# A two-layer hybrid decoder step: gate rows moved into another recurrence, rotary embedding done in the projection's copies, branch steps spread out, wide mask matmuls

## The diff under test

Five things change. (1) mLSTM's gate rows: their VectorE steps are cut into seven groups that stand behind the steps of GLA's state recurrence, and ACT's parts stand behind the keys' copies and the GLA outputs. r_reset is loaded with the first constants. (2) Rotary embedding: the matmul with rot goes. For the 8 query and key blocks the copy out of PSUM becomes four VectorE steps: a stream shuffle that swaps the two halves of the rotated rows, a product with cos, one with sin (which carries the sign), and the sum. cos and sin are multiplied with rB once a layer and are loaded before the fifth attention chunk. (3) GLA's gates: both halves are worked on in one go, with g_v as a second buffer. (4) The branches' steps are split into squares, factors, scaling, high and low parts that stand at several places; lambda is made early in the layer; the spread queries come in the third turn of attention; pieces are put between short matmuls and the counts of pieces change. (5) The mask of a tile of the mLSTM is one matmul of 4 x 128 columns, and in attention one of 256 columns instead of 128 for the first three query blocks.

```diff
 # load queue
+                    sp.dma_start(r_reset[:, :], c["rreset"]).then_inc(s.rreset_in, 16)
...
                     load_loop(sp, "ml", 12, lambda j: KD, lambda i, j: win[:, :, bass.ds(COL_ML + 4 * P * i + P * j, P)])
+                    load_df(3)
+                    sp.wait_ge(s.ml_rows, 2)
+                    sp.dma_start(at(o["m_prompt"]).rearrange("o b h -> h (o b)"), r_m[:, SEQ - 1:SEQ]).then_inc(s.mstore, 16)
+                    sp.dma_start(at(o["m_sample"]).rearrange("o b h -> h (o b)"),
+                                 r_m[:, SEQ + DEC_SEQ - 1:T:DEC_SEQ]).then_inc(s.mstore, 16)
+                    load_df(1)
                     sp.wait_ge(s.g_s, NCH + DEC_BATCH)
...
-                    load_df(4)
-                    sp.wait_ge(s.bn_l, 1)
-                    sp.dma_start(r_reset[:, :], c["rreset"]).then_inc(s.rreset_in, 16)
                     sp.wait_ge(s.tok_copied, TOK["mv"] + 5)
...
-                    load_df(12 - 4)
-                    sp.wait_ge(s.ml_rows, 4)
+                    sp.wait_ge(s.bn_mul, 1)
+                    sp.dma_start(d_cos[:, :], c["cos"]).then_inc(s.trig_in, 16)
+                    sp.dma_start(d_sin[:, :], c["sin"]).then_inc(s.trig_in, 16)
+                    load_df.rest()
 # gla_pe
                     for m in range(2):
                         if m:
-                            fill(4)
-                            pe.wait_ge(s.gz_min, 2)
-                            pe.wait_ge(s.gz_abs, 1)
+                            pe.wait_ge(s.tok_copied, TOK["gv"] + 5)
...
-                    fill(14)
+                    fill(13)
                     pe.wait_ge(s.g_kd, 1)
...
-                        fill(2)
+                        fill(3)
...
                     for b in range(DEC_BATCH):
+                        if b in (2, 6):
+                            fill(1)
...
+                    fill_next(1)
                     pe.wait_ge(s.out_taken, OUT["ml"] + 12)
                     to_tokens_pe(pe, TOK["mv"], [mvf[:, m, :] for m in range(4)])
+                    fill_next(1)
 # gla_dve: order of the end of the gate chain, then one group of row steps behind each state
+                    step(dve.tensor_tensor(g_kg[:, :, :], A[:, 2:4, :], g_kg[:, :, :], ALU.mult))
+                    dve.wait_ge(s.g_e, 4)
+                    dve.tensor_tensor(A[:, 2:4, :], A[:, 2:4, :], g_v[:, :, :], ALU.mult).then_inc(s.g_kd, 1)
                     taken()
...
                         if n == 0:
                             dve.tensor_copy(g_S[:, 0, :, :], ps).then_inc(s.g_s, 1)
+                            rows_cumulated()
                             continue
...
+                        if n == 1:
+                            rows_inputs()
+                        elif n == 2:
+                            rows_maximum()
+                        elif n == 3:
+                            rows_maximum_sample()
+                        elif n == 4:
+                            rows_states()
+                        elif n == 5:
+                            rows_decays(0, SEQ, PT, P, 0)
+                        elif n == 6:
+                            rows_decays(SEQ, T, DEC_BATCH, DEC_SEQ, PT)
 # mlstm_dve
-                        take(dve, OUT["df"] + n, C[:, n, :] if n < 8 else dvf[:, n - 8, :])
+                        if n >= 8:
+                            take(dve, OUT["df"] + n, dvf[:, n - 8, :])
+                            return
+                        out, f = OUT["df"] + n, DK ** -0.5 if n < 4 else 1.0
+                        dve.wait_ge(s.chunk_done, out + 1)
+                        step(dve.stream_shuffle(halves(d_t1[:, :]), out2(out % 2), turned_rows))
+                        step(dve.scalar_tensor_tensor(out=halves(C[:, n, :]), in0=out2(out % 2), scalar=f,
+                                                      in1=halves(d_cos[:, :]), op0=ALU.mult, op1=ALU.mult))
+                        dve.sem_inc(s.out_taken, 1)
+                        step(dve.scalar_tensor_tensor(out=d_t1[:, :], in0=d_t1[:, :], scalar=f, in1=d_sin[:, :],
+                                                      op0=ALU.mult, op1=ALU.mult))
+                        step(dve.tensor_tensor(C[:, n, :], C[:, n, :], d_t1[:, :], ALU.add))
+                        dve.sem_inc(s.rope_done, 1)
...
-                    branch_dve(dve, step, 0, A[:, 4:8, :], taken)
+                    branch_gated(dve, 0, A[:, 4:8, :])
...
+                    dve.wait_ge(s.trig_in, 32)
+                    step(dve.tensor_tensor(d_cos[:, :], d_cos[:, :], rB[:, :], ALU.mult))
+                    step(dve.scalar_tensor_tensor(out=d_sin[:, :], in0=d_sin[:, :], scalar=rsign[:, 0:1], in1=rB[:, :],
+                                                  op0=ALU.mult, op1=ALU.mult))
                     taken()
+                    for q in range(2):
+                        branch_scaled(dve, 0, q)
                     taken()
                     dve.wait_ge(s.ml_col_ps, 1)
 # mlstm_pe
-                    fill(12)
+                    fill(1)
+                    pe.wait_ge(s.bn_ln, HEADS)
                     pe.wait_ge(s.ml_ex, 1)
...
-                    fill(4)
+                    fill(2)
                     pe.wait_ge(s.ml_wi, 2)
...
+                        pe.matmul(M[0:n, 0, 0:HEADS * n].rearrange("p (h t) -> p h t", h=HEADS), eye[0:n, 0:n],
+                                  mask[:, :].unsqueeze(1).to_broadcast([n, HEADS, n]), start=True, stop=False, skip_group_check=True)
                         for hd in range(HEADS):
-                            dst = M[0:n, 0, hd * n:(hd + 1) * n]
-                            pe.matmul(dst, eye[0:n, 0:n], mask[:, :], start=True, stop=False)
-                            mm = pe.matmul(dst, sel[:, hd, 0:n], r_g[:, t0:t0 + n], start=False, stop=True)
+                            mm = pe.matmul(M[0:n, 0, hd * n:(hd + 1) * n], sel[:, hd, 0:n], r_g[:, t0:t0 + n], start=False, stop=True,
+                                           skip_group_check=True)
...
-                            fill(1)
+                            fill(2)
                             pe.wait_ge(s.ml_c, i)
...
-                        fill(1)
+                        fill(2)
                         pe.wait_ge(s.ml_tok, i + 1)
 # attention_dve
-                    for n in range(8):
-                        ps, f = (M01 if n % 2 == 0 else M23), (DK ** -0.5 if n < 4 else 1.0)
-                        dve.wait_ge(s.rope_ps, n + 1)
...
-                        if n in (5, 7):
-                            outputs()
-                    branch_dve(dve, step, 1, B[:, 4:8, :], lambda: None)
+                    branch_gated(dve, 1, B[:, 4:8, :])
+                    outputs(2)
...
                             weights(n)
+                            if n < 2:
+                                branch_scaled(dve, 1, n)
+                            elif n == 2:
+                                queries_apart()
+                            elif n < 5:
+                                branch_low(dve, step, 1, n - 3)
                             outputs()
 # attention_pe
+                    fill(1)
                     pe.wait_ge(s.out_taken, OUT["df"] + 12)
-                    to_tokens_pe(pe, TOK["dv"], [dvf[:, m, :] for m in range(4)])
-                    for n in range(8):
-                        if n >= 2:
-                            fill(1)
-                            pe.wait_ge(s.rope_done, n - 1)
-                        if n == 1:
-                            pe.wait_ge(s.tok_copied, TOK["dv"] + 5)
-                        if n == 4:
-                            branch_pe(pe, 1, fill)
-                            pe.wait_ge(s.bn_ln, 8)
-                        for half in range(2):
-                            mm = pe.matmul(M[:, 2 * (n % 2) + half, 0:HALF], rot[:, :], C[:, n, half * HALF:(half + 1) * HALF],
-                                           start=True, stop=True)
-                        mm.then_inc(s.rope_ps, 1)
+                    to_tokens_pe(pe, TOK["dv"], [dvf[:, m, :] for m in range(4)], fill)
                     fill(2)
+                    branch_pe(pe, 1, fill)
+                    fill(2)
+                    pe.wait_ge(s.bn_ln, 8)
```

More of the change, by code:

```diff
@@ L408, in _ @@
             def _(pe):
+                pe.wait_ge(s.const_in, 13 * 16)
+                pe.matmul(M[:, 3, 0:2], rot[:, :], ones[:, 0:2], start=True, stop=True).then_inc(s.rsign_ps, 1)
+                pe.wait_ge(s.rsign_ready, 1)
                 pe.wait_ge(s.io_in, 2 * 16)
@@ L601, in x_there, with to_tokens_pe @@
             return lambda k: pe.wait_ge(s.xl_ready, KD * n + k + 1)
-        def to_tokens_pe(pe, first, blocks, width=P):
+        def to_tokens_pe(pe, first, blocks, fill=None):
             for i, n in enumerate(TILES):
+                if fill is not None and i >= 2:
+                    fill(1)
                 if first + i >= 2:
@@ new lines, in program, with branch_high, branch_gated, branch_scaled @@
```

(27 more changed lines are left out.)

352 lines of the change are left out of this document (181 added, 171 removed).

## What the kernel has to compute

```python
proj = einsum('bld,de->ble', rmsnorm(h, g_mix), w_in)
gq,gk,gv,gr,glr, mq,mk,mv,mo,mif, dq,dk,dv = split(proj)
log_a = log_sigmoid(glr @ w_gla_gk + b_gla_gk) / 16        # GLA: forget gate of each of 256 key channels
b = cumsum(log_a in the chunk); qg = q*exp(b); kg = k*exp(-b); kd = k*exp(b_last - b)
o = qg S + mask(qg kg^T) v;  S = exp(b_last) S + kd^T v
F = cumsum(log_sigmoid(f)); logD = F_t - F_s + i_s         # mLSTM: two gate rows for each of 4 heads
m = max(m_prev + F, max logD); h = (q C w + mask(q k^T D) v) / max(|den|, exp(-m))
q_d, k_d = rope_partial(dq), rope_partial(dk)              # differential attention, 16 of 64 dims rotated
w = softmax(q1 k1^T) - lam * softmax(q2 k2^T);  attn = w v
```

## Baseline

| | us |
|---|---|
| median of 3 runs (lowest, highest) | 2648.2 (2644.0, 2652.14) |
| profiled execution, its own time | 2658.52 |
| its span, first to last instruction | 2656.7 |
| TensorE busy in it | 2410.3 |
| VectorE, GpSimd, ScalarE busy | 1061.6, 1050.3, 699.1 |
| mean granted TensorE clock | 0.94 of full |

### Its profile

How to read it: one execution, slowest core, us unless ns; L and a number is a source line. 1 busy time by engine, 2 the same in 40 slices (tenths; PEclk the granted TensorE clock), 3 DMA queues, 4 the chain that set the end, 5 groups by cost and what they waited for, 6 DMA issues and landing times. The chain is left out here.

```text
span 2656.7 us, 43652 instructions
## 1 busy us (share of the span) xinstructions
PE 2410.3 (91%) x18072; PEld 2301.7 (87%) x18072; DVE 1061.6 (40%) x1274; ACT 699.1 (26%) x1012; POOL 1050.3 (40%) x472
## 2 busy tenths in 40 slices
PE   5989798799999999999879897969899999999996
PEld 4988787788999999999879886958889999999996
DVE  3152524563235344312433244265523354442136
ACT  3221212232314322222232130123322242222232
POOL 3443323343463444344345332323335544443441
PEclk9998788899999999999989996889999999999998
DMA  4511314113423322223145023141143332222231
GB/s 107 141 49 50 72 32 92 47 57 104 120 72 114 87 87 87 78 88 96 34 98 133 24 57 73 41 91 60 53 120 96 113 88 87 87 87 75 88 91 42
DMA packets 370871, 213.87 MB, mean 81 GB/s; under 512 B 34290, under 2 KB 356951, under 8 KB 370211
## 3 DMA queue, kind: packets, MB, share of 16 engines
q1 hardware_dynamic: 369186, 205.11, 28.2%
q10 hardware_dynamic: 1536, 6.69, 0.7%
HBM read 195.88 MB, written 15.88 MB: 80 GB/s over the span
## 5 line engine op out<-in xcount | busy, mean ns | idle before, releaser
L524 PE MATMUL G<-xH,wH 128*128 128x272 f32 x3616 | 795.6, 302 | 88.0 <-DVE xL L584 41.9
L524 PE MATMUL G<-xL,wH 128*128 128x272 f32 x3616 | 764.4, 294 | 0.0
L524 PE MATMUL G<-xH,wL 128*128 128x272 f32 x3616 | 764.3, 294 | 0.0
L524 PEld LDWEIGHTS G<-xH,wH 128*128 128x128 f32 x3616 | 585.9, 194 | 121.6 <-issue 37.7
L516 POOL TENSOR_TENSOR wL<-raw,wH 128x1024 fp32r<-128x1024 f32 (+2 forms) x186 | 420.9, 2263 | 600.2 <-ACT wH L1783 290.4
L524 PEld LDWEIGHTS G<-xL,wH 128*128 128x128 f32 x3616 | 587.5, 195 | 0.0
L524 PEld LDWEIGHTS G<-xH,wL 128*128 128x128 f32 x3616 | 582.2, 194 | 0.0
L469 POOL TENSOR_TENSOR wH<-raw,ones 128x1024 fp32r<-128x1024 f32 x120 | 232.1, 1934 | 804.3 <-PE G L524 732.0
L472 POOL TENSOR_TENSOR wL<-raw,wH 128x1024 fp32r<-128x1024 f32 x120 | 303.5, 2529 | 9.4
L453 ACT ACTIVATE wH<-raw 128x1024 fp32r<-128x1024 f32 (+2 forms) x116 | 105.5, 911 | 377.0 <-PE G L524 347.5
L1783 ACT ACTIVATE wH<-raw 128x1024 fp32r<-128x1024 f32 x82 | 87.0, 1061 | 325.9 <-PE G L524 325.9
(11 more groups left out here) (342 smaller groups left out, 3113.9 us busy)
## 6 DMA issues: line engine op xcount, KB each, us to landing
raw<-in_w_in SPq DMA_DIRECT2D x72, 512.0 KB, 4.0
raw<-in_w_gate SPq DMA_DIRECT2D x48, 512.0 KB, 3.9
raw<-in_w_ffn_gate SPq DMA_DIRECT2D x44, 512.0 KB, 3.8
raw<-in_w_ffn_up SPq DMA_DIRECT2D x44, 512.0 KB, 3.7
raw<-in_w_branch SPq DMA_DIRECT2D x24, 512.0 KB, 3.4
raw<-in_w_ffn_down SPq DMA_DIRECT2D x32, 384.0 KB, 3.3
raw<-in_w_ffn_down SPq DMA_DIRECT2D x32, 320.0 KB, 3.1
d_kr<-in_cache_k SPq DMA_DIRECT2D x32, 256.0 KB, 2.8
```

The lines of the kernel that those rows point to most:

```text
L524: mm = pe.matmul(G[:, slot, half, 0:HALF], w[n % SPLIT][:, wk, :], x[:, xk, half * HALF:(half + 1) * HALF], start=(start and at == 0 and w ...
```

## Forecast, written ahead of the run

TensorE was taken as the bound: its own work plus gaps and half-clock stretches. Terms of 3 + 2.5 + 18 + 10.5 + 23 + 5 + 1.5 - 5 = 58.5 us a layer, 117 in two, gave 2531 us; range 2490 to 2592.

## Measured

New time over old: 0.965, so faster.

| | us |
|---|---|
| median of 4 runs (lowest, highest) | 2556.69 (2553.78, 2557.26) |
| the kernel before beside it, median of 4 | 2649.02 (2644.0, 2652.14) |
| ratio, 95% interval | 0.965 (0.9638 to 0.9662) |
| profiled execution; its span; mean granted clock | 2556.49; 2554.7; 0.955 |

A forecast was written before the change was run, and what follows sets the result against it.

The forecast's parts named there:

- the load queue and the gate rows as two chains: Before the mLSTM loop: late weight load and gate rows end at the same time, so both must go; both do.
- mLSTM gates: Third stretch, mLSTM gates and first copies: 11 us of gaps for some 22.8, half clock regained; gain 18 a layer.
- the gate rows inside GLA's recurrence at nothing: GLA recurrence: mLSTM gate rows moved into VectorE's gaps there, costed at nothing; up to 18.8 us if the cover fails.
- the shuffle one pass: Rotary copy on VectorE: the stream shuffle costs one pass, 0.72 us; upper bound 2.9.
- the lines that were to be absent: Signs of being right in the profile after: no L1545 line, and PE's 13.0 us wait for wL gone.
- the loop, 10.5: mLSTM loop and sample part: wide mask 3, gaps 2.7, a third of some 30 us half clock, 5; gain 10.5.
- The rotary stretch, 23: Fifth stretch, 51.7 us: rotary matmuls and several waits go, leaving 28.7 us; gain 23 a layer, bounds 17 and 26.
- The port's 5 us a layer: Rotary copies: VectorE steps with two SBUF inputs can wait out a GpSimd pass; 5 us a layer on TensorE's path.
- rival 2: mLSTM part: VectorE paces it, port waits 19 instead of 5 plus some 10 for the shuffle; 2579 us, chance 0.24.
- GLA gates, 12 pieces as cover: First stretch: 12 pieces (19 us) cover a gate chain of 22 to 24 us, wait left about 3.5; gain 3.
- Attention, gain 5 and 1.5: Attention: half the 10.3 us wait of the second scores goes, gain 5; wider masks in place of doubled ones, 1.5.
- the first case: Whole kernel: the stage gains come as summed, 2531 us, chance 0.58.

The follow-up runs named there:

- e6: Kernel before, with only the mLSTM reset row given its own place and loaded early, so the load queue no longer waits for GLA's low part: ratio 0.999.
- e7b: Changed kernel with the rotary copies cut to their first product (no shuffle, sine product or addition): 2533.22 us, ratio 0.957.
- e4: Changed kernel with VectorE's side work in prompt attention spread over later turns (low parts in 6 and 9, queries in 10 to 14): 2523.85 us, ratio 0.954.
- e1: Changed kernel with the attention masks again two matmuls of 128 columns instead of one of 256: 2537.33 us, ratio 0.958.
- e9: Changed kernel with ten more 256-column matmuls, output unread, ahead of the first page transposes of the sample's attention: 2538.45 us, ratio 0.957.

## Review

### Why the prediction was right

In its main mechanisms; that the total fell inside the range is also luck, as said at the end of this section. **Right as worked out**: the load queue and the gate rows as two chains (e6 shows that the loads alone give nothing); mLSTM gates 18 for 20.7, with ml_col 4.4 for 3.5, m_SD 2.9 for 4 and the last copy 2.5 for 1, while the wait for cos and sin held VectorE (4.1 us) and not TensorE; the gate rows inside GLA's recurrence at nothing (85.96 us with six pieces more, where 79.79 and the pieces' 9.6 make 89.4) and the clock kept there (1.00, for 0.94 by this cut); the shuffle one pass (0.78 for 0.72); d_e at 5.2; the lines that were to be absent.

**Right in direction, off in size**: the loop, 10.5 for 17 to 20. Its step that a third of some 30 us at half clock is given back failed: two thirds or more came back, 10 to 13 us for 5. The rotary stretch, 23 for 27.8: after it, nothing waits, 22.38 us for the 28.7 of the working. The port's 5 us a layer: six of the eight sums met GpSimd (2.8 us for 0.72, below), and in the loop TensorE waited for none of them (e7b). Ahead of the loop it did: in the first copy, in the chain before m_cols, the sine product took 2.05 us and the sum 2.78 for 0.72 each, 3.4 more, and TensorE's 4.4 us wait ends with that chain. The prediction had put 3.5 for that wait without the port.

```profile
L1212 DVE STREAM_SHUFFLE d_t<-G x16: 764/776/784, 272.4 to 1600.2; 128x544 f32<-128x544 f32 x16
L1216 DVE SCALAR_TENSOR_TENSOR d_t<-d_t,d_sin x16: 725/828/2047, 274.1 to 1601.9; 128x544 f32<-128x544 f32 x16
L1218 DVE TENSOR_TENSOR C<-C,d_t x16: 724/2775/2800, 276.1 to 1602.7; 128x544 f32<-128x544 f32 x16
```

(duration least, median, most in ns.) By these rows the waits add up to some 14 us a layer, an estimate, near rival 2's 19; the place was wrong, since most of them fall in the loop, where they cost nothing.

**Wrong, three steps.** (a) *GLA gates, 12 pieces as cover*: the ninth piece already needs the first copy, which stands behind the first g_qz, and the chain was 26 us for 22 to 24, as four subtractions took 7.58 us beside GpSimd for 3.87 before; I had put the port on the rotary copies alone. (b) *Attention, gain 5 and 1.5*: the side work was costed by the wait it leaves, not by those it makes. The 5 us at d_e came (10.3 to 5.2), but the work moved into the first turns holds the output slots (3.1 and 3.2 us at the two worst), and behind the second the pieces start 0.46 us apart. The stage lost 6.6 where 6.5 was to be gained; e4 gets 8.7 back by moving that work. The wide mask's 1.5 did not come; it costs about 0.3 (e1). (c) *The sample part* had no term, as no instruction of it changes; it lost 9.5 a layer to the clock. e9 gets them back with all code of the change in place; why the clock fell there stays open.

By mechanism the outcome is the first case, since VectorE doesn't pace the loop (e7b). By the number it is no clearer than the second: 2556.69 lies 25.7 from 2531 and 22.3 from 2579. The forecast was 25.7 us too low, in two parts. One is the footing: the profiled execution before stood 10.3 us over the median and the sum was carried over to the median whole, but the one after stands at its own median. The other is the sum, 117 for 102: 26 less for attention's prompt, 19 for its sample part, 7 for the gates, 5 elsewhere, against 33 more from the loop, the rotary stretch, the mLSTM gates and GLA, and the port's 10, whose real price is in the stages' own waits. So gains of 57 us that did not come stand against 43 that were not forecast, and most of the two cancel: the steps came out less well than their sum.

### What to carry over

Account for half-clock time beside waits: a stage's length is pieces, gaps, and 0.46 of its time at half clock, and here the last is of the size of the gaps (in layer 0's seven stages before, by the columns, some 55 us lost to the clock for some 70 idle). Side work moved into the covered places must be checked against the slots that it holds up, turn by turn. And before a difference of 10 or 20 us is put down to an edit, look in the trace whether a stage with unchanged code has moved.

### What the hardware showed beyond that

- A stage of unchanged instructions has two or three lengths in the profiled executions (101.5, 111.2, 114.1 us), and edits elsewhere flip it from one to another. Its start, or what TensorE does just before it, may decide; neither is shown.
- TensorE can be busy all through a stretch by the profile and have the low clock: 20.5 of 20.5 us at 588.00, granted 0.50, behind and among small matmuls of 4 and 16 columns (e9 section).
- The same 256-column mask matmul takes 0.205 us in a pair ahead of score matmuls and 0.126 in a row of ten, the changed kernel first, then e9:

```profile
438.94 0.48 PE L1620 MATMUL M<-negR,identR 128*128 128x256 f32 x2
439.35 0.49 PE L1628 MATMUL M<-C 64*128 64x128 f32 x4
```

```profile
555.68 1.42 PE L1676 MATMUL M<-negR,identR 128*128 128x256 f32 x10 [0.47 <-DVE oraw_d L1556]
556.94 0.60 PE L1688 MATMUL M<-identR,d_kr 128*128 128x128 f32 x4
```

- A VectorE copy of 16 columns with a single SBUF input waits for GpSimd too (2.23 us for 0.18), so the prediction's "two SBUF inputs" was too narrow. The Trainium skill (SBUF — State Buffer, "SBUF: two separate sides") has the lock for operations in a two-port mode as well; the row fits that, but doesn't show the copy's mode.
